# Weighted sums on VectorE done in two halves of 1024 columns, behind two successive weight splits

## The diff under test

`modulate` takes a half (`hf`) and sums 1024 of the 2048 columns; only the second half raises `ada_used`. The first half stands behind the split of the block where the whole sum stood, the second behind the split of the next one. In the first layer's output product the first half stands one block earlier and the second where the sum was.

```diff
-        def modulate(dve, i, v, k, to, last=True):
+        def modulate(dve, hf, i, v, k, to, last=True):
             dve.drain()
             dve.wait_ge(ada_landed[i % 2], 16 * (i // 2 + 1))
-            o = acc[to][:, :]
+            cols = slice(hf * 1024, (hf + 1) * 1024)
+            o, ada = acc[to][:, cols], ada_ring[:, i % 2, cols]
             if to < 2 and k == 0:
-                done = dve.tensor_scalar(o, ada_ring[:, i % 2, :], c_col[:, v, 0:1], None, ALU.mult)
+                done = dve.tensor_scalar(o, ada, c_col[:, v, 0:1], None, ALU.mult)
             else:
-                done = dve.scalar_tensor_tensor(o, ada_ring[:, i % 2, :], c_col[:, v, k:k + 1], o, ALU.mult, ALU.add)
-            if last:
+                done = dve.scalar_tensor_tensor(o, ada, c_col[:, v, k:k + 1], o, ALU.mult, ALU.add)
+            if last and hf == 1:
                 done.then_inc(ada_used, 1)
...
+        def into_modulate_dve(dve, ab, s, hf):
+            i = s // 64
+            slots = ADA_SLOTS_C if not ab else ADA_SLOTS_FIRST if s < 64 else ADA_SLOTS
+            if s % 64 not in slots:
+                return
+            j = slots.index(s % 64)
+            if ab:
+                j += 8 * i
+                modulate(dve, hf, j // 2, j % 2, j // 2, j % 2, j % 2 == 1)
+            elif j % 5 == 4:
+                modulate(dve, hf, 24 + 6 * i + 2 + j // 5 * 3, 0, 8 + 2 * i + j // 5, 2)
+            else:
+                k = j // 5 * 2 + j % 5 // 2
+                modulate(dve, hf, 24 + 6 * i + j // 5 * 3 + j % 5 // 2, j % 5 % 2, 4 * i + k, j % 5 % 2, j % 5 % 2 == 1)
...
                 split_lo_dve(dve, g, s)
...
+                for hf in range(2):
+                    into_modulate_dve(dve, ab, s - hf, hf)
...
-                if ab and s % 8 == 7:
-                    modulate(dve, 16 + s // 8, 0, s // 8, 2)
-                if not ab and s in ADA_SLOTS_OUT:
-                    k = ADA_SLOTS_OUT.index(s)
-                    modulate(dve, 48 + k, 0, k, 0)
+                for hf in range(2):
+                    if ab and s % 8 == 6 + hf:
+                        modulate(dve, hf, 16 + s // 8, 0, s // 8, 2)
+                    if not ab and s - hf in ADA_SLOTS_OUT:
+                        k = ADA_SLOTS_OUT.index(s - hf)
+                        modulate(dve, hf, 48 + k, 0, k, 0)
...
                 for i in range(28):
-                    if s == 72 + i * 11 // 3:
+                    for hf in range(2):
+                        if s == 72 + i * 11 // 3 + hf:
...
-                if s % 4 == 0 and 12 <= s < 60:
-                    modulate(dve, 84 + (s - 12) // 4, 0, 4 + (s - 12) // 4, 3)
+                if s % 4 < 2 and 12 <= s < 60:
+                    modulate(dve, s % 4, 84 + (s - 12) // 4, 0, 4 + (s - 12) // 4, 3)
```

More of the change, by code:

```diff
@@ L746, in layer_dve @@
                 split_lo_dve(dve, g, s)
-                i = s // 64
                 if ab and s == 40:
                     lam_dve(dve)
[L750 to L761, removed]
+                for hf in range(2):
+                    into_modulate_dve(dve, ab, s - hf, hf)
             if not ab:
@@ L1406, in lat_gemm_dve @@
                 for i in range(28):
-                    if s == 72 + i * 11 // 3:
[L1408 to L1411, removed]
+                    for hf in range(2):
+                        if s == 72 + i * 11 // 3 + hf:
+                            if i == 24:
+                                dve.wait_ge(bias_row_landed, 32)
+                            grp, k = (3, 8 + i) if i < 8 else (4, i - 8) if i < 24 else (5, i - 24)
+                            modulate(dve, hf, 56 + i, 0, k, {3: 0, 4: 1, 5: 3}[grp])
         def gate_blocks_pe(pe, ks, block):
```

## What the kernel has to compute

```python
def ada_modulation(cond, w, b):
    m = jax.nn.silu(cond) @ w + b          # w: 2048 x 12288
    return jnp.split(m[:, None, :], 6, axis=-1)

def modulate(h, shift, scale):
    return h * (1 + scale) + shift

m_lat = ada_modulation(c, ada_w[l], ada_b[l])          # latent stream: six rows
m_ctx = ada_modulation(c_ctx[None, :], ada_w[l], ada_b[l])   # context stream: shift and scale are used
hc = modulate(rmsnorm(x_ctx, norm_mix[l]), m_ctx[0], m_ctx[1])
hl = modulate(rmsnorm(x_lat, norm_mix[l]), m_lat[0], m_lat[1])
pl = hl @ w_in[l]
x_lat = x_lat + m_lat[2] * (y_l @ w_out[l])
```

## Where the time went without the edit

| | |
|---|---|
| time, median of 3 runs | 3269.28 us (3259.94 to 3271.04) |
| profiled execution: its time, its span | 3268.68 us, 3266.7 us |
| busy share of PE, DVE, ACT | 94%, 73%, 58% |
| moved by DMA, mean over the span | 241 GB/s |
| first and last whole sum of line 593 | 59.1 us, 1630.8 us |

### Profiler output for the unedited kernel

How to read it: one execution, slowest core, us unless ns; L and a number is a source line. 1 busy time by engine, 2 the same in 40 slices (tenths; PEclk the granted TensorE clock), 3 DMA queues, 4 the chain that set the end, 5 groups by cost and what they waited for, 6 DMA issues and landing times.

```text
span 3266.7 us, 44841 instructions
## 1 busy us (share of the span) xinstructions
PE 3062.3 (94%) x12354; PEld 2131.3 (65%) x12354; DVE 2397.7 (73%) x4371; ACT 1894.9 (58%) x4174; POOL 334.7 (10%) x444
## 2 busy tenths in 40 slices
PE   8999999999999999988987799899999999999998
PEld 6777878888787877766775222222222788888886
DVE  6787776788767567866858899988888555555556
ACT  5555545555556765454454577777777555555555
POOL 1000000000000000000000333333333000000001
PEclk9999999999999999988999555555555899999999
DMA  7666666776666657950843799999999655555553
GB/s 251 206 206 206 213 226 219 237 253 232 226 219 227 180 162 260 351 206 14 300 133 117 310 385 388 352 370 380 380 358 381 230 189 189 190 191 192 193 193 142
DMA packets 213731, 788.43 MB, mean 241 GB/s; under 512 B 17730, under 2 KB 18450, under 8 KB 151522
## 3 DMA queue, kind: packets, MB, share of 16 engines
q1 hardware_dynamic: 158864, 406.89, 36.9%
q0 software_dynamic: 51344, 370.53, 30.2%
q10 hardware_dynamic: 3396, 9.43, 0.8%
HBM read 781.55 MB, written 5.24 MB: 241 GB/s over the span
## 4 chain that ended last, share of the span: by engine, by line
PE 58%; DVE 16%; DMA 15%; ACT 5%; issue 4%; DVEq 2%; ACTq 0%; POOLq 0%; POOL 0%; SPq 0%
DMA u_ring<-in_peer_u,idx 12%; PE bank L538 10%; PE bank L540 10%; PE bank L539 10%; PE bank L2786 7%; PE bank L2788 7%; PE bank L2787 7%; DVE u_ring L2606 5%; DVE w_lo L529 3%; DVE acc L593 2%; ACT w_hi L525 2%; DMA raw<-in_w_in 1%; PE bank L2518 1%; DMA ada_ring<-in_ada_w 1%; ACT prob L920 1%
## 5 line engine op out<-in xcount | busy, mean ns | idle before, releaser
L525 ACT ACTIVATE w_hi<-raw 128x512 fp32r<-128x512 f32 x1008 | 621.6, 630 | 664.8 <-PE bank L540 585.2
L529 DVE TENSOR_TENSOR w_lo<-raw,w_hi 128x512 fp32r<-128x512 f32 x1008 | 667.3, 692 | 340.0 <-ACT w_hi L525 335.6
L538 PE MATMUL bank<-w_hi,xt_hi 128*128 128x512 f32 x1632 | 660.0, 404 | 40.8 <-DVE w_lo L529 40.5
L2606 DVE CUSTOM_DVE_ANT_0 u_ring<-u_ring,bank 128x1024 f32<-128x1024 f32 x512 | 604.6, 1218 | 86.4 <-DMA u_ring<-in_peer_u,idx 62.7
L539 PE MATMUL bank<-w_lo,xt_hi 128*128 128x512 f32 x1632 | 638.7, 391 | 0.0
L540 PE MATMUL bank<-w_hi,xt_lo 128*128 128x512 f32 x1632 | 638.5, 391 | 0.0
L2518 PE MATMUL bank<-row_ring,three 3*128 3x512 bf16 x1024 | 512.2, 616 | 46.4 <-DVE act_in L2606 30.2
L2705 DVE TENSOR_TENSOR w_lo<-v_raw,w_hi 128x512 fp32r<-128x512 f32 x496 | 343.3, 693 | 278.3 <-ACT w_hi L2678 277.3
L2678 ACT ACTIVATE w_hi<-v_raw 128x512 fp32r<-128x512 f32 x496 | 313.2, 632 | 313.4 <-PE bank L2788 313.4
L2786 PE MATMUL bank<-w_hi,vw_hi 128*128 128x512 f32 x992 | 391.7, 395 | 2.8 <-DVE w_lo L2705 2.8
L538 PEld LDWEIGHTS bank<-w_hi,xt_hi 128*128 128x128 f32 x1632 | 307.9, 189 | 125.5 <-DVE w_lo L529 51.1
(11 more groups left out here) (449 smaller groups left out, 3285.3 us busy)
## 6 DMA issues: line engine op xcount, KB each, us to landing
v_raw<-in_peer_v SPq DMA_DIRECT2D x128, 1024.0 KB, 4.8
ada_ring<-in_ada_w POOLq DMA_DIRECT2D x96, 1024.0 KB, 6.0
raw<-in_w_in_ab SPq DMA_DIRECT2D x128, 512.0 KB, 4.0
raw<-in_w_in_c SPq DMA_DIRECT2D x128, 512.0 KB, 4.4
raw<-in_w_in SPq DMA_DIRECT2D x120, 512.0 KB, 4.5
raw<-in_w_out_ab SPq DMA_DIRECT2D x32, 512.0 KB, 4.7
raw<-in_w_out_c SPq DMA_DIRECT2D x32, 512.0 KB, 5.5
raw<-in_w_out SPq DMA_DIRECT2D x32, 512.0 KB, 6.9
```

Of the source, the lines that this page charges most:

```text
L525: act.activation(w_hi[:, s % WS, :], raw[:, q % RAW, s % KC, :], ACT.Copy).then_inc(hi_ready, 1)
L529: dve.tensor_tensor(w_lo[:, s % WS, :], raw[:, s // KC % RAW, s % KC, :], w_hi[:, s % WS, :].bitcast(F32), ALU.subtract).then_inc(raw_used, 1)
L538: pe.matmul(o, a_hi, b_hi, start=kk == 0, stop=False, skip_group_check=True)
L2606: dve.tensor_tensor_reduce(u, u, bank[:, 2 * hf:2 * hf + 2, :].rearrange("p b n -> p (b n)"), 1.0, 0.0, ALU.mult, ALU.add, (act_in, act_ha ...
```

## Forecast, written ahead of the run

The prediction took TensorE to set the pace in the weight stages, fed by VectorE, with TensorE's idle time to be won. Its terms, 7 + 4 - 3 = 8 us less, gave 3261 us, between 3248 and 3276.

## On the chip

The edit cost 0.75% of the run time.

The changed kernel takes 3294.74 us (median of 4 runs, 3291.27 to 3301.07) against 3268.35 us before (3259.94 to 3271.04): a ratio of 1.0075, with a 95% interval of 1.0056 to 1.0094. It is 26 us slower; 3261 us had been forecast, at most 3276.

The account below looks back on a forecast made before the run.

Parts of the forecast that it names:

- 7 us won: Weight stages of the two layers: half of TensorE's 13 waits for a split (14.7 us) hang on a sum, 7 us less.
- 4 us won: Second layer: one sum per 64 blocks stands between exponentials and weighing; its second half comes behind, 1.25 us four times, 4 us counted.
- 3 us lost in the latent projection: Latent projection: a quarter of the stage's 28 sums, with some DVE time, costs 3 us.
- A burst (the time that one sum holds VectorE) shrinks by 1.1 us: VectorE in the weight stages: a half sum should take 1.25 us against 2.35 us for a whole one.
- TensorE's 13 waits for a split: Two layers, before the change: TensorE waits 14.7 us, 13 times, for a split; half counted as hanging on a sum.
- The rest of the kernel is untouched: Everything outside the three counted terms (7 won, 4 won, 3 lost) was taken as unchanged, with no time counted.
- Two halves are 2.5 us against 2.35 us: VectorE's cost of a sum: two halves of an estimated 1.25 us each against one whole sum of 2.35 us.
- A slot of the ring is freed later: Ring slot free only after the second half, some 0.8 us later; latent projection leaves 7.5 us for a load of 8.45 us.
- the way it would end slower: Latent projection: all 28 loads late by 0.8 us, TensorE paying all, 22 us against 7 + 4, about 3280 us; slower 0.15.

## Looking back

### Why the prediction was wrong

The change makes the kernel 26 us slower (3294.74 against 3268.35 us) for two reasons of about the same size, both in the two layers (slot 62 is the sum behind weight block 62 of every 64, and so on; the cluster is slots 28, 31 and 34; times by blocks come from lining up the starts of the same block's first matmul in both traces). Main cause one: the second half of the sum at slot 62 was moved behind a split that waits for the softmax's exponentials. The whole sum had filled a hole in VectorE's work; the half now stands between the exponentials and the weighing that TensorE waits for, and the eight groups of 64 together lose 14.8 us. With only that slot whole again the kernel took 3280.67 us and the place lost nothing. Main cause two: in the cluster VectorE had no idle time, and there the change loses 13.9 us: two halves cost 0.31 us more than a whole sum (4.56 against 4.25 us for a sum and three splits), and in the second layer the load for slot 31 came 0.7 to 1.9 us late. With slots 24, 28, 31 and 34 whole the kernel took 3281.00 us; with both places whole 3266.76 us, as before. Of the forecast's three terms, 7 us won was nothing, 4 us won was 3.1 us, and 3 us lost in the latent projection was nothing; the 14.8 and 13.9 us were not in its sum, which took the rest of the kernel as untouched.

- **A burst (the time that one sum holds VectorE) shrinks by 1.1 us, half of TensorE's 13 waits for a split hang on a sum, 7 us won.** This step failed. The waits for a split grew from 14.7 to 21.1 us: 5.1 us are new ones in the second layer, and the other 16.0 us are no less than before. With both places whole and every other sum in halves they were 14.5 us, 14 times, so shorter bursts elsewhere won nothing either. The 13 waits had not been placed. Twelve lie in the first 285 us, and the last at 1047.7 us; in the second layer's weight blocks, with whole sums, TensorE never waited for a split, and in the changed kernel it does so 12 times. Only three of the 13, 2.5 us in all, end with a split that VectorE did straight behind a whole sum (slot 34 of the first layer); the others end behind other work of VectorE, behind a late ScalarE, or with a split that GpSimd held up (last section). The line before (10 to 285 us), after (540 to 1070 us), and with both places whole (10 to 1075 us):

```profile
PE bank L538 <- DVE w_lo L529: 12.7, 12, 1.5
```

```profile
PE bank L538 <- DVE w_lo L529: 5.1, 12, 1.2
```

```profile
PE bank L538 <- DVE w_lo L529: 14.5, 14, 2.1
```

  In the cluster the splits came late because VectorE had more work than TensorE for nine blocks on end: already before, 4.25 us against some 4.1 us for a sum and three splits, which the four buffered blocks of the second layer still covered, and 4.56 us after. The share of busy time over the whole layer hides this. There the sum of VectorE's work counts, not its largest piece, and cutting a piece adds to the sum.
- **The second half at one slot of the second layer comes behind the weighing, 4 us won.** Right, and near in size: blocks 11 to 24 won 3.1 us, some 1.1 us in three of the four groups. The timeline of slot 14, before and after:

```profile
852.10 2.35 DVE L593 SCALAR_TENSOR_TENSOR acc<-ada_ring,c_col,acc 128x2048 f32<-128x2048 f32 x1
...
854.59 0.87 PE L960 MATMUL bank<-eye_sb,prob 128*128 128x128 f32 x6 [1.59 <-DVE stat L934]
```

```profile
873.87 1.28 DVE L594 SCALAR_TENSOR_TENSOR acc<-ada_ring,c_col,acc 128x1024 f32<-128x1024 f32 x1
...
875.29 0.87 PE L966 MATMUL bank<-eye_sb,prob 128*128 128x128 f32 x6 [0.51 <-DVE stat L940]
...
875.91 1.28 DVE L594 SCALAR_TENSOR_TENSOR acc<-ada_ring,c_col,acc 128x1024 f32<-128x1024 f32 x1
```

- **The rest of the kernel is untouched.** This step failed too: it put slot 62 at nothing, without a reason. The prediction asked of one slot on which side of the weighing the second half falls, and not of the others. At slot 62 both halves stay ahead of the weighing, and the second moves from one side of the exponentials to the other: 14.8 us, the largest term, missing from the sum. Halves left behind the same split, without the move, lost nothing there (-0.4 us).
- **Two halves are 2.5 us against 2.35 us.** The size was short: 2 times 1.285 us is 2.57 us, and with the drain ahead of each half it is 0.31 us more per sum in the running work, where 0.15 us had been counted. The Trainium skill, VectorE: DVE Perf Modes, section "The TRN2 errata", says that such an operation pays a fixed latency per instruction, so that one large tile pays once and many small ones each; the trace agrees (2352 ns for 2048 columns, 1285 ns for 1024, so 218 ns that don't shrink).
- **A slot of the ring is freed later, so loads come late, and this costs 3 us in the latent projection**, and the way it would end slower, 22 us there. The mechanism is real and the place was wrong. (By its own numbers a quarter of 28 loads, each 0.8 us late, is 5.6 us and not 3; nothing hangs on it.) In the latent projection VectorE's waits for the load did grow, from 4.0 to 11.2 us, but TensorE's waits for splits didn't, and from its first block to its last the stage took 281.3 us against 281.7 us. The two waits there, before (1240 to 1430 us) and after (1265 to 1456 us):

```profile
DVE acc L593 <- DMA ada_ring<-in_ada_w: 4.0, 6, 1.5
...
PE bank L538 <- DVE w_lo L529: 8.0, 11, 1.4
```

```profile
DVE acc L594 <- DMA ada_ring<-in_ada_w: 11.2, 12, 1.8
...
PE bank L538 <- DVE w_lo L529: 6.7, 15, 1.5
```

  It cost about 6 us in the second layer instead, at slot 31, whose load waits for slot 24: there VectorE had nothing to spare. With slot 24 alone whole in that layer, the waits for that load were gone and blocks 28 to 45 lost 3.4 us in place of 10.1 us (one execution).

What stays open: how the cluster's remaining 7 us divide between the two halves' time and their place. With both halves behind the same split it lost 6.0 us, so most of it is their time. That kernel took 3285.79 us, some 8 us more than its expectation, and what it lost behind the layers has no cause shown.

### What to carry to other kernels

Background work that is spread over an in-order engine has a place as well as a length: before a piece is moved by one step, ask for each slot what the next step waits for, and whether the piece leaves a hole that nothing else fills. Cutting work in pieces lowers the longest burst and raises the sum; where an engine has no idle time for several steps on end, only the sum counts, and a busy share averaged over the stage doesn't show such places. To find where a change lost its time, line the two traces up by the same piece of work; the sums of waits showed half of it here.

### What the runs showed of the hardware

ScalarE's switch to the exponential's table took 1.28 us at slot 62, and the first exponential followed at once (722.79 to 724.09 us); it makes the hole between ScalarE's splits there wider (722.77 to 725.86 us) than at slot 14 (848.29 to 850.06 us), where no such load precedes the exponentials. The Trainium skill, ScalarE: Activation LUTs, section "What ACT_TABLE_LOAD costs", gives 1283 ns for the load, with which the trace agrees, and a drain of 1380 ns beside it, which doesn't show ahead of this exponential. The load's row before:

```profile
722.79 1.28 ACT L920 ACT_TABLE_LOAD   x1
```

A two-input operation of VectorE that met GpSimd's own multiply took until the end of it or longer. In all seven traces GpSimd does two such multiplies of 2.4 us in the first layer, and each time one VectorE operation under way was stretched: a split from 0.69 to some 3.3 us, or an operation of two columns from 0.16 to 2.52 us. No other split of a weight block took over 0.9 us. No run moved the multiply. The first one, before (three splits in 4.58 us; three others took 1.89 us at 61.41 us):

```profile
65.66 4.58 DVE L529 TENSOR_TENSOR w_lo<-raw,w_hi 128x512 fp32r<-128x512 f32 x3
...
66.67 2.41 POOL L1004 TENSOR_TENSOR h<-h,subln 128x1024 f32<-128x1024 f32 x1
```
